# Prompt attention on half-row scores, with softmax weights on VectorE and plain transposes

**Profiler page.** One profiled execution on the slowest core, in us unless ns is written; L12 is line 12 of the kernel. 1 busy time (PEld: TensorE's weight loads), 2 busy tenths in 40 slices (PEclk: granted clock), 3 DMA queues, 4 the chain that ended last, 5 costly groups with the idle time before them and its releaser, 6 DMA issues.

```text
span 2283.6 us, 37396 instructions
## 1 busy us (share of the span) xinstructions
PE 2069.0 (91%) x15032; PEld 1882.1 (82%) x15032; DVE 857.9 (38%) x1839; ACT 655.2 (29%) x1110; POOL 863.8 (38%) x537
## 2 busy tenths in 40 slices
PE   7988889969789998999989998899967899999996
PEld 6987878858679998999979987665635789999995
DVE  7474856665433200121141134665543332002113
ACT  3342324322224201221141312434323242112212
POOL 3445454456346513454443322000000366435541
PEclk9999989979899989999989988999988999999998
DMA  4212113131221234222222432000073112222221
GB/s 158 74 47 92 67 38 121 38 134 56 90 74 55 83 76 136 77 83 84 83 74 74 167 110 81 1 1 1 14 254 131 65 56 83 79 79 83 83 83 51
DMA packets 53393, 184.55 MB, mean 81 GB/s; under 512 B 7070, under 2 KB 11838, under 8 KB 50720
## 3 DMA queue, kind: packets, MB, share of 16 engines
q1 hardware_dynamic: 41424, 138.05, 18.1%
q0 software_dynamic: 9568, 41.69, 5.0%
q10 hardware_dynamic: 2288, 3.23, 0.4%
HBM read 158.20 MB, written 27.28 MB: 81 GB/s over the span
## 4 chain that ended last, share of the span: by engine, by line
PE 70%; DVE 13%; issue 7%; POOL 3%; ACT 3%; DMA 1%; SPq 1%; ACTq 0%; POOLq 0%; DVEq 0%
PE dense L1150 49%; PE dense L1429 3%; DVE tile L1748 2%; PE bS L1347 2%; PE bM L1513 2%; PE bS L1227 2%; DVE tile L1658 2%; PE bX L1513 2%; PE dense L1528 2%; PE dense L1465 2%; POOL split L634 1%; POOL xs L739 1%; PE bS L1465 1%; DMA tile<-in_win 1%; POOL hid L750 1%
## 5 line engine op out<-in xcount | busy, mean ns | idle before, releaser
L1150 PE MATMUL dense<-xs,split 128*128 128x288 f32 x6848 | 988.7, 302 | 40.8 <-POOL xs L739 21.2
L1150 PEld LDWEIGHTS dense<-xs,split 128*128 128x128 f32 x6848 | 953.2, 193 | 75.5 <-issue 66.3
L634 POOL TENSOR_TENSOR split<-ring,split 128x1024 fp32r<-128x1024 f32 x212 | 543.0, 2562 | 858.2 <-ACT split L857 835.9
L857 ACT ACTIVATE split<-ring 128x1024 fp32r<-128x1024 f32 x212 | 224.9, 1061 | 883.2 <-PE dense L1150 862.5
L1150 PE MATMUL dense<-hid,split 128*128 128x288 f32 x3072 | 420.3, 299 | 6.0 <-POOL split L634 6.0
L1150 PEld LDWEIGHTS dense<-hid,split 128*128 128x128 f32 x3072 | 419.6, 192 | 6.2 <-POOL split L634 6.2
L1670 DVE SCALAR_TENSOR_TENSOR tile<-tile,dense 128x576 f32 (+1 forms) x56 | 42.2, 754 | 487.3 <-PE dense L1150 487.3
L1813 DVE TENSOR_SCALAR sq<-dense 128x576 f32<-128x576 f32 x64 | 48.6, 759 | 320.4 <-PE dense L1150 314.4
L832 POOL DMA_DIRECT2D o_win<-tile x8 | 4.3, 542 | 340.4 <-DMA tile<-in_win 340.4
L750 POOL TENSOR_TENSOR hid<-sq,hid 128x576 f32 x64 | 76.6, 1196 | 0.0
L1070 ACT ACTIVATE tile<-tile,tile 128x128 f32<-128x128 f32 (+3 forms) x128 | 69.9, 550 | 7.4 <-DVE tile L1962 7.4
(11 more groups left out here) (302 smaller groups left out, 2275.7 us busy)
## 6 DMA issues: line engine op xcount, KB each, us to landing
ring<-in_w SPq DMA_DIRECT2D x212, 512.0 KB, 3.2
tile<-in_state POOLq DMA_DIRECT2D x4, 2048.0 KB, 10.0
o_sssm<-tile POOLq DMA_DIRECT2D x4, 2048.0 KB, 8.0
tile<-in_cmp POOLq DMA_DIRECT2D x32, 256.0 KB, 3.2
tile<-in_sel SPq DMA_DIRECT2D x32, 256.0 KB, 3.7
tile<-in_win SPq DMA_DIRECT2D x8, 1024.0 KB, 7.6
o_win<-tile POOLq DMA_DIRECT2D x8, 1024.0 KB, 6.1
o_kv<-tile POOLq DMA_DIRECT2D x1, 3456.0 KB, 13.5
```

What stands on the lines that cost most here:

```text
L634: pool.tensor_tensor(split[:, j, 1, :], ring[:, j, :], split[:, j, 0, :].bitcast(F32), ALU.subtract).then_inc(w_split, 1)
L857: act.activation(split[:, j, 0, :], ring[:, j, :], ACT.Copy).then_inc(w_hi, 1)
L1150: mm = pe.matmul(dense[:, 2 * par + h_, 0:HT], split[:, j, w, cols], v[:, kk, h_ * HT:(h_ + 1) * HT], start=kk == 0 and t == 0, stop=kk == ...
```

**Old kernel.**

| What | Value |
|---|---|
| Median of three executions | 2284.88 us (2284.74 to 2286.71) |
| Profiled execution | 2285.33 us, span 2283.6 us |
| TensorE, VectorE, ScalarE busy in the span | 2069.0, 857.9, 655.2 us |
| Prompt attention | about 1400 to 1665 us of the span |
| New tokens' attention | about 1665 to 1750 us |
| Score products, all eight shapes, TensorE busy | 84.6 us |
| Chain of waits at the second, third and fourth query tile: VectorE's part | 1448.85 to 1455.4, 1504.23 to 1510.8, 1580.92 to 1587.5 us |
| Chain of waits on window loads among the new tokens | 7.92, 6.65 and 6.70 us |

**Reference program.**

```python
s_c = jnp.einsum('qgrd,cgd->qgrc', qq, kc) * scale + bias_c
p_c = softmax_masked(s_c, m_c)
o_c = jnp.einsum('qgrc,cgd->qgrd', p_c, vc)
...
p_s = softmax_masked(s_s, m_s)
o_s = jnp.einsum('qgrm,qgmd->qgrd', p_s, vg)
...
p_w = softmax_masked(s_w, m_w)
o_w = jnp.einsum('qgrk,kgd->qgrd', p_w, vwb)
o = gf[..., 0:1] * o_c + gf[..., 1:2] * o_s + gf[..., 2:3] * o_w
```

**Change tried.** The query heads and keys of a group lie in one half of the 128 rows. The score products read only that half, in place of all rows against keys padded with zeros, and the order of the heads alternates between the halves. VectorE multiplies the probabilities by 1/sum and the gate in place, and TensorE transposes them plainly, through three banks in place of two. The compressed tile becomes the last of its item. Transposes and values run over one list of tiles, in pairs across items; scores run three items ahead, and the compressed scores of the next query tile are made one item ahead. For the new tokens there are five pairs of cache buffers; GpSimd issues the window loads and copies the window rows from input to output directly, in DRAM.

```diff
-        skv = [kv0[0], ct[0], kv2[0]]
-        wkv = [kv0[1], ct[1], kv2[1]]
+        skv = [kv0[0], ct[0], kv2[0], kvT[:, 4:8, 0:NP_TOK], kvT[:, 0:4, 0:NP_TOK]]
+        wkv = [kv0[1], ct[1], kv2[1], kvT[:, 8:12, 0:NP_TOK],
+               Vt[:, 0:4].rearrange("p c b g d -> p c (b g d)")]
...
-        diag = sq[:, :, 0:GR * P].rearrange("p u (k q) -> p u k q", k=GR)
...
+        COMPRESSED_TILES = {prob_tiles(u)[1] - 1 for _, _, _, br, u in ITEMS if br == 0}
+        PROB_TILES = [(u, t) for u in range(len(ITEMS)) for t in range(*prob_tiles(u))]
+        HEAD_ORDER = (0, 2, 1, 3)
+        TBANK = [bX, bM, dense[:, 2, :]]
+        OBANK = dense[:, 3, :]
+        def pb(u, r):
+            if u % 4 < 3:
+                return Pb[u % 4][:, r, :]
+            return kvT[:, (6, 7, 10, 11)[r], 0:NP_TOK]
...
+        def buffer_free(eng, b, keys):
+            if b == 0 or (b == 1 and not keys):
+                eng.wait_ge(cc_ready, NB + 1)
+            elif b == 1:
+                eng.wait_ge(pv_done, prob_tiles(max(range(2, len(ITEMS), 4)))[1])
+            elif b == 2:
+                eng.wait_ge(rows_loaded, 16 * NH)
+                eng.wait_ge(sc_read, GR * len(ITEMS))
+            elif b < KVB:
+                eng.wait_ge(pv_done, prob_tiles(len(ITEMS) - 1)[1])
+            else:
+                eng.wait_ge(no_done, b - KVB + 1)
...
             for b in range(NB):
...
+                buffer_free(sp, b, True)
                 for pg in range(NPG):
                     page = sp.value_load(ptab[0:1, b * NPG + pg:b * NPG + pg + 1], min_val=0, max_val=NPHYS - 1)
                     sp.dma_start(skv[b % KVB][:, pg, :], a["sel"][page, :, :]).then_inc(kv_loaded[b % KVB], 16)
...
+            def load_window(b):
+                buffer_free(pool, b, False)
+                pool.dma_start(wkv[b % KVB], a["win"][b, :, :, :]).then_inc(win_loaded[b % KVB], 16)
+            load_window(0)
+            load_window(1)
             for b in range(NB):
-                pool.wait_ge(kv_loaded[b % KVB], 80 * (b // KVB + 1))
-                pool.dma_start(a["o_win"][b, :, :, :], wkv[b % KVB]).then_inc(win_stored[b % KVB], 16)
-            windows_stored(pool)
+                pool.dma_start(a["o_win"][b, :, :, :], a["win"][b, :, :, :]).then_inc(win_kept, 16)
+            for b in range(2, NB):
+                load_window(b)
...
+                copies = [t for t in range(*prob_tiles(u)) if t % 2 == 0]
+                for i in range(GR):
+                    if u + 2 < len(ITEMS):
+                        exp_(u + 2, i)
+                    if i == 1 and u and u % 4 == 0:
+                        keep_o(u - 1)
+                    if i and copies:
+                        copy_probs(copies.pop(0))
+                assert not copies
+                if u % 8 == 7 and u + 1 < len(ITEMS):
+                    exp_compressed(ITEMS[u][0] + 1)
+            keep_o(len(ITEMS) - 1)
...
-                for k, (h_, r, _) in enumerate(item_heads(u)):
+                for i, k in enumerate(HEAD_ORDER):
+                    h_, r, _ = item_heads(u)[k]
                     if u:
-                        pe.wait_ge(sc_read, 4 * (u - 1) + k + 1)
-                    pe.matmul(SB[k][:, 0:(qt + 1) * P], qT[:, gp * GR + r, tok(qt)],
-                              kvT[:, 4 * (br + 1) + 2 * h_ + gp, 0:(qt + 1) * P], start=True, stop=True
+                        pe.wait_ge(sc_read, GR * (u - 1) + i + 1)
+                    if i == GR - 1 and u % 8 == 2 and u > 2:
+                        pe.wait_ge(pc_read, qt + 1)
+                    pe.matmul(SB[k][:, 0:(qt + 1) * P], qT[half_of(h_), gp * GR + r, tok(qt)],
+                              kvT[half_of(h_), 4 * (br + 1) + gp, 0:(qt + 1) * P], start=True, stop=True
                               ).then_inc(sc_done, 1)
...
             def compressed_scores(qt):
                 if qt:
...
+                    pe.wait_ge(sc_read, GR * (8 * qt + 2))
                 for m in range(8):
...
+                    mm = pe.matmul(SB[3][:, m * 2 * NCMP:(m + 1) * 2 * NCMP], qT[:, m, tok(qt)],
                                    kcp[:, m // GR].rearrange("p h c -> p (h c)"), start=True, stop=True)
                 mm.then_inc(pcs_done, 1)
+            def transposes(t, u):
+                qt, _, _, br, _ = ITEMS[u]
+                kt = t - prob_tiles(u)[0]
+                if t >= 3:
+                    pe.wait_ge(pt_ready[(t - 3) % 2], (t - 3) // 2 + 1)
+                if t in COMPRESSED_TILES:
+                    pe.wait_ge(pc_ready, qt + 1)
+                elif kt == 0:
+                    pe.wait_ge(scaled, u + 1)
+                for r, (_, _, head) in enumerate(item_heads(u)):
+                    out = TBANK[t % 3][0:tile_rows(t), r * P:(r + 1) * P]
+                    if t in COMPRESSED_TILES:
+                        mm = pe.transpose(out, Pc[:, head, :], ident[:, :])
+                    else:
+                        mm = pe.transpose(out, pb(u, r)[:, kt * P:(kt + 1) * P], ident[:, :])
+                mm.then_inc(tp_done[t % 2], 1)
+            def values(t, u):
+                qt, gp, rr, br, _ = ITEMS[u]
+                kt = t - prob_tiles(u)[0]
+                if kt == 0 and u and u % 4 == 0:
+                    pe.wait_ge(o_ready, u // 4)
+                pe.wait_ge(pt_ready[t % 2], t // 2 + 1)
+                for h_ in range(2):
+                    g = 2 * gp + h_
+                    v = vc[:, NB, g, :] if t in COMPRESSED_TILES else Vt[:, kt, br, g, :]
+                    mm = pe.matmul(OBANK[half_of(g), rr * 2 * P:(rr + 1) * 2 * P], v,
+                                   PT[t % 4][:, h_ * 2 * P:(h_ + 1) * 2 * P],
+                                   start=br == 0 and kt == 0, stop=br == 1 and kt == qt)
+                mm.then_inc(pv_done, 1)
...
+            for u in range(3):
+                if u == 0:
+                    pe.wait_ge(pc_read, 1)
+                scores(u)
+            for p in range(0, len(PROB_TILES) + 2, 2):
+                for u, t in PROB_TILES[p:p + 2]:
+                    if t == prob_tiles(u)[0]:
+                        if u % 8 == 7 and u + 1 < len(ITEMS):
+                            compressed_scores(ITEMS[u][0] + 1)
+                        if u + 3 < len(ITEMS):
+                            scores(u + 3)
+                    transposes(t, u)
+                if p:
+                    for u, t in PROB_TILES[p - 2:p]:
+                        values(t, u)
...
-            for br in range(2):
-                k0 = 4 * (br + 1)
-                dve.tensor_copy(kvT[HD:P, k0 + 2:k0 + 4, 0:NP_TOK], kvT[HD:P, k0:k0 + 2, 0:NP_TOK])
-                last = dve.memset(kvT[0:HD, k0 + 2:k0 + 4, 0:NP_TOK], 0.0)
-            link(dve, "dve", last)
-            dve.memset(vc[:, NB], 0.0)
-            for br in range(2):
-                last = dve.memset(kvT[HD:P, 4 * (br + 1):4 * (br + 1) + 2, 0:NP_TOK], 0.0)
-            last.then_inc(k_padded, 1)
-            dve.wait_ge(k_padded, 1)
+            dve.memset(vc[:, NB], 0.0).then_inc(v_padded, 1)
+            dve.wait_ge(v_padded, 1)
...
+            def copy_probs(t):
+                dve.wait_ge(tp_done[1], t // 2 + 1)
+                if t >= 4:
+                    dve.wait_ge(pv_done, t - 3)
+                rows = tile_rows(t)
+                dve.tensor_copy(PT[t % 4][0:rows, :], TBANK[t % 3][0:rows, :]).then_inc(pt_ready[1], 1)
+            def weigh(u):
+                dve.wait_ge(ex_done, u + 1)
+                dve.reciprocal(wt[:, u % 2, :], sm[:, u % 4, :]).then_inc(wt_ready, 1)
+                dve.wait_ge(wt_ready, u + 1)
+                qt, _, _, br, _ = ITEMS[u]
+                n = (qt + 1) * P
+                for r, (_, _, head) in enumerate(item_heads(u)):
+                    gate = gates[:, qt, 3 * head + 1 + br:3 * head + 2 + br]
+                    last = dve.tensor_scalar(pb(u, r)[:, 0:n], pb(u, r)[:, 0:n], wt[:, u % 2, r:r + 1], gate,
+                                             ALU.mult, ALU.mult)
+                last.then_inc(scaled, 1)
             dve.wait_ge(strips_loaded, 16)
-            maxima(0)
-            maxima(1)
-            for qt, gp, rr, br, u in ITEMS:
-                if u % 8 == 0:
-                    compressed_probs(qt)
-                dve.wait_ge(ex_done, u + 1)
-                link(dve, "dve", dve.reciprocal(wt[:, u % 2, :], sm[:, u % 2, :]))
-                w_ = wt[:, u % 2, :].rearrange("p (h j) -> p h j", h=2)
-                gate = gates[:, qt, :].rearrange("p (g r c) -> p g r c", g=NKV, r=GR)
-                link(dve, "dve", dve.tensor_tensor(w_, w_, gate[:, 2 * gp:2 * gp + 2, 2 * rr:2 * rr + 2, 1 + br],
-                                                   ALU.mult))
-                for k in range(4):
-                    last = dve.tensor_scalar(diag[:, u % 2, k, :], ident[:, :], wt[:, u % 2, k:k + 1], None, ALU.mult)
-                last.then_inc(wt_ready, 1)
-                if u + 2 < len(ITEMS):
-                    maxima(u + 2)
```

(149 more changed lines are left out.)

30 lines of the change are left out of this document (removed).

**Outcome.** The kernel now needs 4.1% less time.

The kernel takes 2193.95 us (median of four executions, 2188.1 to 2195.8) against 2285.8 us before: the ratio is 0.9594, with a 95% interval of 0.9575 to 0.9613. The forecast was 2212 us, 2188 to 2246. The profiled execution took 2194.1 us, its span is 2192.4 us.

What follows compares the result with a forecast made beforehand. The prediction took TensorE, busy 240 of 265 us, to bound prompt attention, with VectorE as the next limit, and window-load waits to hold up the new tokens. It summed 2285 - 55 - 18 = 2212 us, range 2188 to 2246.

Steps and rivals of the forecast that it cites:

- prompt attention, 55 us in the sum: Prompt attention: the stretch of 265 us should take about 210 us, 55 us less.
- Plain transposes, forecast at 38 us of TensorE: Prompt attention: one record in place of two-pass float32 products; halving 93 us should free about 38 us of TensorE.
- Compressed scores an item ahead, forecast at 18 us: Prompt attention: hides the VectorE chain of about 6.5 us that stops TensorE at three later query tiles, 18 us.
- VectorE as the next limit: Prompt attention: VectorE stays near 165 to 170 us busy; with waits and start-up the stretch takes about 210 us.
- the estimate of 40: Prompt attention, VectorE: 128 added multiplications of 128 to 512 columns come to about 40 us, against 28.0 us of diagonal building lost.
- Half-row scores not counted on: Prompt attention: scores may run in pairs and their 84.6 us lose a third, not counted because VectorE becomes the next limit.
- New tokens, forecast at 18 us: New tokens' attention: about 21 us of window-load waits in three places; moved DMA work and five buffers take back 18 us.
- Slower after all, by 40 us of weights in front of the transposes: Prompt attention: unhidden VectorE multiplications add 40 us, plain transpositions gain only about 30: near 2295 us; chance of slower 0.03.

**Why the prediction was right in direction and too small in size.**

**The main cause.** Of about 92 us, prompt attention gave 73.7: its length went from 264.4 to 190.7 us. With the old diagonal products and full-row scores put back and all else as changed, it was 229.2 us, so the rest of the change there, which is the new order of the work, gave 35.2 us. Taking the diagonal products away again brought it to 198.3 us (30.9 us), and the half-row scores to 190.7 us (7.6 us). The new tokens gave the other 18.7 us (81.9 to 63.2 us). So the main cause is that TensorE gets through prompt attention faster, by two steps of about equal size: a new order of its work and halved transposes, together 66 us of the 92. The shares of the last two steps hang on which comes first: with half-row scores already in, the plain transposes were worth 22.0 us of the stretch, and with the diagonal still there, the half-row scores 16.5. Each of these lengths is from one profiled execution; executions of one kernel differ by up to 13 us in all.

**The term that was mis-sized: prompt attention, 55 us in the sum and 73.7 measured.** This is nearly the whole miss. On TensorE's side the forecast named two savings, 38 us for the transposes and 18 for the compressed scores. The order of the work, for which only these 18 us stood, was worth 35.2 us. What was left out is the pairing of tiles: two tiles' transposes, then two tiles' values. With the tiles taken one by one, beside diagonal products and full-row scores, the kernel took 17.6 us more (2229.58 to 2247.16 us, and 14.7 us of prompt attention in the traces), and TensorE 3.35 us for two tiles in place of 3.00. The rhythm could be read before the change, in TensorE's timeline:

```profile
1622.28 1.05 PE L1513 MATMUL bX<-sq,tile 128*128 128x128 f32 x8
1623.17 1.06 PE L1513 MATMUL bM<-sq,tile 128*128 128x128 f32 x8
1624.15 0.65 PE L1528 MATMUL dense<-tile,tile 128*64 128x256 f32 x4
1624.74 1.16 PE L1513 MATMUL bX<-sq,tile 128*128 128x128 f32 x8
1625.83 0.65 PE L1528 MATMUL dense<-tile,tile 128*64 128x256 f32 x4
1626.41 1.16 PE L1513 MATMUL bM<-sq,tile 128*128 128x128 f32 x8
```

From start to start, a tile's transposes took 0.89 us between scores and other transposes, 0.98 between transposes and values, and 1.09 between values and values; a whole tile took 1.67 us (1624.74 to 1626.41). The Trainium skill, TensorEngine Tiling (Array Packing), "Key Properties", says that a change of the tiling mode drains TensorE. The transposes use 128x128 tiles and the values 128x64, so each change of work is such a switch, and the 0.2 us between 0.89 and 1.09 agree. Pairs and compressed scores together held 25.9 us of prompt attention. The other 9.3 us of the order are waits of TensorE that are gone; which edit took them away stays open.

**Plain transposes, forecast at 38 us of TensorE: right in kind.** A product with the diagonal is two records, a transpose is one. TensorE's busy time for them went from 91.5 to some 50 us, a little more than the forecast; the kernel gained less. With the diagonal put back and full-row scores in both kernels, the kernel went from 2197.97 to 2229.58 us, 31.6 us. With half-row scores it was 21.6 us, as VectorE then sets the pace for part of the time. The Trainium skill, TensorE: Matmul & The Clock Gate, "Terms", gives the transpose mode as four times faster for FP32. Against the product that it replaces, the trace shows a factor of two: a second tile of four takes about 0.5 us where the product takes 0.98 to 0.99.

**Compressed scores an item ahead, forecast at 18 us: right in size, but not by the wait alone.** With them put back at the first item of each query tile, the kernel took 14 us more by the medians and 18 us by the ratios to the kernel before. The forecast had TensorE stopped for the 6.5 us of VectorE's chain at each of three places. Before the change it stood still for only 3.9, 2.8 and 2.5 us there, as score products ran beside the first part of the chain; this is the first place:

```profile
1449.57 1.03 PE L1465 MATMUL bS<-tile,tile 128*128 128x256 f32 x4
1454.26 0.95 PE L1510 MATMUL bX<-ident,tile 128*32 128x128 f32 x4 [3.67 <-DVE tile L1935]
1455.41 2.08 PE L1513 MATMUL bM<-sq,tile 128*128 128x128 f32 x8 [0.20 <-DVE sq L1979]
1457.42 0.81 PE L1525 MATMUL dense<-tile,tile 128*64 128x256 f32 x4
```

Behind each wait the eight transposes took 2.08 us where they usually take 1.05 to 1.16, and the mean granted clock of these three places was 0.82 to 0.90, against 1.00 in most of the stretch. So a wait cost its own length and a time at the lower clock behind it.

**VectorE as the next limit: right in kind, its floor wrong.** The forecast was 165 to 170 us busy, and 210 us for the stretch with waits and start-up. It was busy 163.6 us, and the stretch took 187 to 191 us; some 23 us of the 187 were waits, not 40. The busy time came out partly by luck: the multiplications by the weights took 48.5 us, 8.5 more than the estimate of 40, and the separate product of weights and gates, 5.3 us before, was gone, which the forecast didn't count. With 20.9 us of the multiplications left out, prompt attention was 12.6 us shorter and the kernel 11 us faster. With 14.1 us taken off TensorE, by half-row in place of full-row scores, prompt attention was 7.6 us shorter. A little over half showed in either case: both engines hold the stretch up.

**Half-row scores not counted on: nearly right.** Their products do run in pairs, 1.92 us for an item's four heads in place of 3.43. With scores over full rows and the plain transposes kept, the kernel took 2197.97 us, a ratio of 0.9597 to before, against 0.9594 for the change. In the traces they are worth 7.6 us of prompt attention: 9.9 us gained in the last two query tiles, and 2.2 lost in the first.

**New tokens, forecast at 18 us: right, 18.7 us by the traces.** Three waits for window loads, 21.3 us in the chain, became one of 7.9 us for selected pages: 13.4 of the 18.7 us. TensorE's busy time there also fell, from 50.4 to 48.0 us, at a mean granted clock of 0.95 in place of 0.86. In the six runs with more of TensorE's old work, whose prompt attention took 212 us or more, no wait for a load stands in the chain, and the new tokens took 60.6 to 62.8 us. The DMA traffic moved the way it was forecast: 68 GB/s in prompt attention after and 27 before, and 187 against 218 GB/s among the new tokens, by an estimate from these rates and lengths some 6 MB. How much is due to the moved stores and how much to the five buffers wasn't tried.

**Slower after all, by 40 us of weights in front of the transposes: didn't happen.** The weights take VectorE's time, 12.6 us of the stretch for the 20.9 us that were left out, but TensorE hardly stands waiting for them: 0.6 us in front of the plain transposes in bank bX, and nothing in front of those in the other two banks. The scores run three items ahead.

**What to carry to other kernels.**

Count what an order of work saves apart from what an instruction saves: alternating transposes and products on 128x64 tiles cost 0.18 us a tile here, and doing them two and two was worth as much as hiding three waits. When one engine's work is cut, take its busy time and that of the next engine as floors, but read the waits off the trace: allowing 40 us of waits on top of VectorE's 165 to 170 us was the most expensive guess of this forecast. Once two engines are busy for 168 and 164 of 187 us, a saving in one of them shows only in part: 7.6 of 14.1 us for TensorE's half-row scores, 12.6 of 20.9 us for VectorE's weights.

**What the runs showed of the hardware.**

Products on the two halves of the rows ran side by side even when the program put both heads of one half ahead of the other: the first passes of either half started 0.02 us apart (1551.36 and 1551.38 us), and the kernel took 2194.93 us against 2193.95. The order of the heads didn't matter.

With half-row scores the granted clock rose later. From 1410 to 1420 us it was 0.50, the lower level of 1.2 GHz, in all five runs with half-row scores, and 0.67 to 0.78 in the kernel before and the five runs with full-row scores; from 1420 to 1430 us it was 0.53 to 0.83 against 0.91 to 1.00. This goes with a first query tile that takes 38.7 us in the change and 36.5 with full rows. Why the clock rises later wasn't tried.

VectorE's multiplication of float32 data by two scalars per row took 343 ns for 128 columns and 543 ns for 512, which is 0.52 ns a column; the instruction for the sum with a bias and its maximum, which reads the scores from PSUM, took 282 ns for 128 and 418 ns for 256, which is 1.06 ns a column. The Trainium skill, VectorE: DVE Perf Modes, "Mode 2×_2P", says that an operation with a single tensor in SBUF uses both read ports and gives two results a cycle even for fp32; the ratio of two agrees. By these figures some 275 ns of an instruction don't depend on the columns (an estimate: 343 less 128 times 0.52), and with two columns it took 286 ns. That is why leaving out nearly all columns took only 20.9 of the 48.5 us.
